# The last pieces of a token mix spread over more blocks of the up projection, and the down weights loaded in five parts

## The chip, the cores and the metric

The kernel runs on the 8 cores of one Trainium2 chip, each with its own engines: TensorE (PE), VectorE (DVE), ScalarE (ACT), GpSimd (POOL) and SyncE (SP, which only issues transfers). Each engine works through its own list of instructions in order, and semaphores order the engines among one another. The metric is the device time of the slowest core in microseconds (us). Cores 0 to 3 are one die, 4 to 7 the other.

## The reference, cut to what matters

One layer: a token mix with two kinds of linear recurrence, then a feed-forward part with a causal convolution of width 3 over positions.

```python
h = _rmsnorm(x, w_norm1[l])
mix, sa, sb = _token_mix(h, pos, s_a[l], s_b[l], w_in[l], ...)
    # per head: readout o, normed, times silu(g); concatenated; o @ w_out
x = x + mix
h = _rmsnorm(x, w_norm2[l])
up = h @ w_up                                   # 1024 -> 2 * 2816
ext = concatenate([buf, up], axis=1)
c = conv_b + sum(ext[:, j:j + nt] * conv_w[j] for j in range(3))
u, g = split(c, 2, axis=-1)
x = x + (silu(g) * u) @ w_down                  # 2816 -> 1024
y = _rmsnorm(x, w_norm_f)
```

Eight prompts of 2048 positions and 128 samples of 8 positions are computed, and the new recurrent and convolution states are returned.

## The kernel before

Each core takes one prompt, 16 pieces of 128 positions, and 16 samples, which make one more piece of 128 rows, number 16. The kernel has two phases. In the first, steps 0 to 16 each take a piece through the input projection, the scores, the readout (`Po`, `so`), the state update (`Pu`, `Sadd`), the moments of the readouts (`stats` on VectorE, eleven small instructions `mvp` on POOL), the normed readouts (`onx`, eight ScalarE instructions, one per head), their gating (`ogx` on VectorE), their transposes (`Pog`, copied back by `ogTx` on ScalarE), the output projection (`Py`, 16 matmuls), the residual (`x1x`), squares and normed rows (`sq2`, `rs2`, `xn2x`), their transposes (`T2`) and the copy to the feed-forward's input (`h2x`). Pieces trail behind by one to three steps, so when the last step ends, pieces 14, 15 and 16 are unfinished.

The second phase has four stages of four prompt pieces (512 positions). A stage runs 22 up blocks c and then the down matmuls. A block is two halves f of 8 matmuls (lines 1148 to 1164), gate first, each into one of four PSUM banks, f % 4. For each half ScalarE copies the bank with the third tap of the convolution (line 1465) and the last two columns (1470), VectorE adds the other two taps (1801, 1804), and behind the pair ScalarE takes silu (1435) and POOL the product into actT (782). TensorE may overwrite a bank when VectorE is done with it (`e.wait_ge(d_cv, f - 3)`), and ScalarE may overwrite a cc buffer when POOL's product two blocks back is done.

The seam lies in the first stage. Behind its block c each engine runs its own `tail(c)` with what is left of pieces 14 to 16. So the order of all of it is written out by hand, once per engine: in the TensorE, ScalarE, VectorE and POOL functions a `tail` lists which step stands behind which block.

The down weights Wfo (22 slices of 1024 columns) lie where buffers of the token mix lay: slices 0 to 5 over qkT, ktok and vv, 6 to 8 over the gates sg, 9 to 12 over scores and state copies, 13 to 18 over og, ogT, work buffers and oS, 19 to 21 over xn2, h2st and a state buffer. The up weights of blocks 18 to 21 (`Wfi[:, 16:20]`) lie over the output projection's weights and wait for its last matmul (`t_y` of 34). All these loads are issued by POOL in its tail, on one queue, and cast from f32 to bf16 on the way. `Pdn` waits at the first slice of each part. In the first stage the down matmuls go over slices 0 to 12 for three results and then over 13 to 21.

Of the kernel before, what the change touches and what calls it, by code (L numbers as in the profile page):

```python
# [48 lines left out]
def build_program():  # L49
# [285 lines left out]
    with contextlib.ExitStack() as stack:  # L335
        def sem(name):
            return stack.enter_context(nc.semaphore(name))
# [5 lines left out]
        l_win = [sem("l_win%d" % i) for i in range(8)]  # L343
        l_wout, l_wnf = sem("l_wout"), sem("l_wnf")
        l_wfi = [sem("l_wfi%d" % i) for i in range(10)]
        l_wfo = [sem("l_wfo%d" % i) for i in range(3)]
        l_sin, o_sin = [sem("l_sin%d" % i) for i in range(3)], [sem("o_sin%d" % i) for i in range(3)]
        l_sc, o_sc = [sem("l_sc%d" % i) for i in range(2)], [sem("o_sc%d" % i) for i in range(2)]
        o_x1 = [sem("o_x1_%d" % i) for i in range(4)]
# [185 lines left out]
        def pool(e):  # L535
# [11 lines left out]
            def load_wfo(j, ca, cb):  # L547
                e.dma_start(out=Wfo[:, ca:cb], in_=w_fo_d[:, ca:cb], max_dma_last_dim=8192).then_inc(l_wfo[j], 16)
# [57 lines left out]
            def mvp(k):  # L606

                m = mv[k % 2]
                te = tab[:, 16:24] if k == 16 else tab[:, 8:16]
                b6 = m[:, 0:48].rearrange("p (h c) -> p h c", c=6)  # L610
                sm, df, vr, nh, s2 = pw[:, 0:8], pw[:, 8:16], pw[:, 16:24], pw[:, 24:28], pw[:, 28:32]
                e.wait_ge(d_mv, k + 1)
                if k >= 2:
                    e.wait_ge(a_on, k - 1)
                e.tensor_tensor(out=sm, in0=b6[:, :, 1], in1=b6[:, :, 4], op=ALU.add)
                e.tensor_tensor(out=df, in0=b6[:, :, 1], in1=b6[:, :, 4], op=ALU.subtract)
                k_ = own.mark(e.tensor_tensor(out=vr, in0=b6[:, :, 2], in1=b6[:, :, 5], op=ALU.add))
# [12 lines left out]
                e.wait_ge(p_mv, k + 1)  # L630
                e.tensor_tensor(out=m[:, 56:60], in0=nh, in1=m[:, 52:56], op=ALU.mult).then_inc(p_nm, 1)
# [47 lines left out]

            def tail(c):  # L680

                if c == 2:
                    rs2(14)
                    mvp(15)
                elif c == 4:
                    mvp(16)
                elif c == 6:
                    rs2(15)
                elif c == 8:

                    e.wait_ge(t_o, 16)
                    e.wait_ge(t_u, 16)
                    load_wfo(0, 0, 6)
                elif c == 9:
                    e.wait_ge(t_y, 34)
                    e.dma_start(out=Wfi[:, 16:20].rearrange("p c k a f -> p c (k a f)"), in_=w_fi_d[:, 18:22],
                                max_dma_last_dim=8192).then_inc(l_wfi[9], 16)
                    e.wait_ge(d_og, 17)
                    load_wfo(1, 6, 13)
                elif c == 10:  # L700
                    rs2(16)
                elif c == 13:
                    e.wait_ge(t_xn2, 17)
                    e.wait_ge(o_h2, 16 * 12)
                    e.wait_ge(o_sin[2], 16 * n_sin(2))
                    load_wfo(2, 13, 22)

            def yrs(r):
                e.wait_ge(a_ysq, r + 1)
# [86 lines left out]
        def tensor(e):  # L796
# [302 lines left out]
            def tail(c):  # L1099

                if c == 0:
                    Psc(16)
                    Pog(14)
                elif c == 1:
                    Py(14, 0)
                    Py(14, 1)
                    Pu(15)
                elif c == 2:
                    Po(15)
                elif c == 4:  # L1110
                    T2(14)
                elif c == 5:
                    Pog(15)
                elif c == 6:
                    Py(15, 0)
                    Py(15, 1)
                elif c == 8:
                    Pog(16)
                elif c == 9:
                    T2(15)  # L1120
                    Py(16, 0)
                    Py(16, 1)
                elif c == 12:
                    T2(16)

            def Pdn(s, ti, hf, nd, c):

                n = DOWN[s][ti]
                if nd == 0 and c in (0, 6, 13):
                    e.wait_ge(l_wfo[(0, 6, 13).index(c)], 16)  # L1130
# [87 lines left out]
        def scalar(e):  # L1218
# [72 lines left out]
            def onx(k):  # L1291
                m = mv[k % 2]
                e.wait_ge(p_nm, k + 1)
                if k >= 1:
                    e.wait_ge(t_og, k)
                else:
                    e.wait_ge(d_kT, 3)
                for h in range(8):
# [6 lines left out]
                ins.then_inc(a_on, 1)  # L1305

            def ogTx(k):
                e.wait_ge(t_og, k + 1)
# [91 lines left out]
            def tail(c):  # L1400

                if c == -1:
                    for u in units(16):
                        rets(u)
                elif c == 0:
                    ogTx(14)
                elif c == 2:
                    sq2(14)
                elif c == 3:
                    onx(15)  # L1410
                    xn2x(14)
                elif c == 5:
                    ogTx(15)
                    onx(16)
                elif c == 6:
                    sq2(15)
                elif c == 7:
                    xn2x(15)
                elif c == 8:
                    ogTx(16)  # L1420
                elif c == 10:
                    sq2(16)
                elif c == 11:
                    xn2x(16)

            def silu(f):
# [76 lines left out]
        def vector(e):  # L1503
# [246 lines left out]
            def tail(c):  # L1750

                if c == -1:
                    ogx(14)
                elif c == 0:
                    mask(16)
                elif c == 1:
                    x1x(14)
                    Sadd(15)
                elif c == 2:
                    stats(15)  # L1760
                elif c == 3:
                    stats(16)
                elif c == 4:
                    ogx(15)
                    h2x(14)
                elif c == 6:
                    ogx(16)
                    x1x(15)
                elif c == 9:
                    h2x(15)  # L1770
                elif c == 10:
                    x1x(16)
                elif c == 12:
                    h2x(16)

            def products(q):
# [154 lines left out]
```

## Time and profile before

| | us |
|---|---|
| median of 3 runs (982.72 to 983.46) | 983.24 |
| the profiled execution | 988.64 |
| its span (slowest core, core 2) | 987.1 |
| spans of the eight cores | 972.3 to 987.1 |
| TensorE busy on core 2 | 913.6 (93%) |
| VectorE, ScalarE, POOL busy on core 2 | 628.0, 508.7, 375.2 |

The profiled execution is one run of its own. A timeline line merges equal instructions that follow one another: its start, the time from the first's start to the last's end, the engine and line, what was read and written, and how many there were; in brackets stands how long the engine stood idle before it and who released it. A matmul of 512 columns is listed with 0.38 us but the next starts 0.216 us after it at the full clock, since they overlap. Granted clock 1.00 is 2.4 GHz.

### The profile page before, as it was taken

What the parts mean: (1) busy time and instruction counts of PE and PEld (TensorE: products, weight loads), DVE (VectorE), ACT (ScalarE), POOL (GpSimd) and SP (SyncE); (2) the same over time, 40 slices, a digit from 0 to 9 for tenths busy, and PEclk for the clock granted to TensorE, in tenths of its full rate; (3) what the DMA queues carried; (4) which work ended last, traced back from release to release, by engine and by line L of the source; (5) the groups of instructions that cost most, each with busy time, mean ns of one, the idle gap of its engine ahead of it and who ended that gap; (6) DMA issues with size and microseconds to landing.
All of it is one profiled execution on the core that took longest, in us unless ns stands there. A gap on an engine that the chain in (4) does not pass through costs nothing.

```text
span 987.1 us, 20157 instructions; the slowest of 8 cores (972.3 to 987.1 us)
## 1 busy us (share of the span) xinstructions
PE 913.6 (93%) x5948; PEld 486.5 (49%) x6000; DVE 628.0 (64%) x1091; ACT 508.7 (52%) x1137; POOL 375.2 (38%) x725
## 2 busy tenths in 40 slices
PE   2977999999999999987999999999999999999996
PEld 2634665555555555643434444444444444444443
DVE  1744667767777777747567326888268882688822
ACT  3233666666677777565645204666145661456610
POOL 5015455555444444463333103444134441344410
PEclk9987999999999999998888888899999999999999
DMA  8994325232333223499399522001130011300012
GB/s 168 170 199 137 91 91 133 91 101 102 100 102 101 102 101 101 119 168 189 93 165 201 120 86 86 6 8 49 43 129 12 7 49 43 112 26 6 7 43 106
DMA packets 33128, 92.83 MB, mean 94 GB/s; under 512 B 3456, under 2 KB 9856, under 8 KB 33024
## 3 DMA queue, kind: packets, MB, share of 16 engines
q1 hardware_dynamic: 25632, 63.77, 19.0%
q0 software_dynamic: 7392, 27.79, 17.3%
q8 instruction: 52, 0.85, 0.4%
q14 instruction: 52, 0.43, 0.1%
HBM read 88.68 MB, written 30.65 MB: 121 GB/s over the span
## 4 chain that ended last, share of the span: by engine, by line
PE 58%; ACT 14%; DVE 10%; issue 9%; POOL 5%; DMA 2%; ACTq 1%; DVEq 0%; POOLq 0%; SPq 0%
PE ps L1164 18%; PE ps L1139 17%; PE ps L834 10%; PE ps L1002 5%; DVE cc L1801 3%; ACT og L1303 3%; DVE cc L1804 2%; PE ps L826 2%; ACT cc L1465 2%; DMA RA_win<-w_in 2%; ACT og L1301 2%; ACT ff L1243 1%; PE ps L1179 1%; ACT qkT L1289 1%; PE ps L959 1%
## 5 line engine op out<-in xcount | busy, mean ns | idle before, releaser
L1164 PE MATMUL ps<-h2T,RA_wfi 128*128 128x512 bf16 x1280 | 303.2, 396 | 3.5 <-DVE cc L1804 3.5
L1164 PEld LDWEIGHTS ps<-h2T,RA_wfi 128*128 128x128 bf16 x1280 | 126.2, 101 | 159.6 <-issue 60.8
L834 PE MATMUL ps<-RA_win,hT 128*128 128x512 bf16 x784 | 183.9, 386 | 2.0 <-issue 0.4
L1139 PE MATMUL ps<-Wfo,actT 128*128 128x512 bf16 x688 | 159.3, 394 | 1.0
L1801 DVE SCALAR_TENSOR_TENSOR cc<-ps,convw,cc 128x511 f32<-128x511 f32 x176 | 131.2, 746 | 45.0 <-ACT carry L1470 44.3
L1465 ACT ACTIVATE cc<-ps,convw 128x512 f32<-128x512 f32 x176 | 133.7, 779 | 44.1 <-PE ps L1164 41.3
L1804 DVE SCALAR_TENSOR_TENSOR cc<-ps,convw,cc 128x510 f32<-128x510 f32 x176 | 131.7, 748 | 19.7 <-DVE cc L1801 1.8
L782 POOL TENSOR_TENSOR actT<-cc,sgl 128x512 bf16<-128x512 f32 x88 | 103.3, 1174 | 82.1 <-DVE cc L1804 66.7
L834 PEld LDWEIGHTS ps<-RA_win,hT 128*128 128x128 bf16 x816 | 78.6, 99 | 85.2 <-issue 6.3
L1139 PEld LDWEIGHTS ps<-Wfo,actT 128*128 128x128 bf16 x704 | 70.7, 101 | 88.9 <-issue 27.0
L1435 ACT ACTIVATE sgl<-cc 128x512 bf16<-128x512 f32 x88 | 55.4, 630 | 102.3 <-POOL cc L763 90.1
L1832 DVE TENSOR_TENSOR X<-ps,X 128x512 f32<-128x512 f32 x34 | 23.2, 690 | 117.9 <-PE ps L1139 117.9
L1499 ACT ACTIVATE xj<-X 128x1024 bf16<-128x1024 f32 x17 | 18.0, 1057 | 140.9 <-DVE X L1832 140.9
L763 POOL TENSOR_TENSOR cc<-cc,hl 128x2 f32<-128x2 f32 x132 | 25.9, 196 | 132.9 <-DVE cc L1804 132.9
L1002 PE MATMUL ps<-RA_wout,ogT 128*128 128x512 bf16 x269 | 62.2, 385 | 8.0 <-ACT ogT L1313 7.9
L1620 DVE TENSOR_TENSOR scm<-ps,cbf 128x1024 bf16<-128x1024 f32 x16 | 19.6, 1224 | 66.3 <-PE ps L946 66.3
L710 POOL TENSOR_SCALAR st<-st 128x1 f32<-128x1 f32 x17 | 3.2, 190 | 141.0 <-ACT xj L1499 141.0
L1002 PEld LDWEIGHTS ps<-RA_wout,ogT 128*128 128x128 bf16 x272 | 25.8, 98 | 44.0 <-issue 19.1
L815 PE MATMUL ps<-hT,RA_win 128*128 128x128 bf16 x544 | 35.1, 226 | 4.2 <-ACT sg L1270 2.4
L585 POOL TENSOR_SCALAR st<-st 128x1 f32<-128x1 f32 x14 | 2.8, 197 | 92.7 <-ACT xn L1225 92.7
L826 PE MATMUL ps<-hT,RA_win 128*128 128x128 bf16 x544 | 34.3, 223 | 2.5 <-DMA RA_win<-w_in 2.5
L815 PEld LDWEIGHTS ps<-hT,RA_win 128*128 128x128 bf16 x544 | 32.7, 101 | 6.5 <-issue 6.5
(178 smaller groups left out, 1340.9 us busy)
## 6 DMA issues: line engine op xcount, KB each, us to landing
X<-x SPq DMA_DIRECT2D x18, 512.0 KB, 4.9
x1s<-X SPq DMA_DIRECT2D x17, 512.0 KB, 3.1
X<-x1s SPq DMA_DIRECT2D x17, 512.0 KB, 3.4
y<-X SPq DMA_DIRECT2D x17, 512.0 KB, 2.6
RA_win<-w_in POOLq DMA_DIRECT2D x8, 1024.0 KB, 27.7
Sin<-ss SPq DMA_DIRECT2D x16, 512.0 KB, 5.1
nss<-Sin SPq DMA_DIRECT2D x16, 512.0 KB, 4.3
RA_wfi<-w_fi POOLq DMA_DIRECT2D x8, 1024.0 KB, 22.0
```

The lines of the kernel that those rows point to most:

```text
L782: e.tensor_tensor(out=actT[:, c, :], in0=cc[f % 4][:], in1=sgl[j % 2][:], op=ALU.mult).then_inc(p_act, 1)
L815: ins = e.matmul(quarter(fbank(i), h), lhsT=Win[:, FA, k, h * 128:(h + 1) * 128], rhs=hT[i % 3][:, k, :], start=k == 0, stop=k == 7)
L826: ins = e.matmul(quarter(qbank(i), h), lhsT=Win[:, QA, k, h * 128:(h + 1) * 128], rhs=hT[i % 3][:, k, :], start=k == 0, stop=k == 7)
L834: ins = e.matmul(bank(bk), lhsT=hT[i % 3][:, k, :], rhs=Win[:, m, k, :], start=k == 0, stop=k == 7)
L1002: ins = e.matmul(bank(O0 + hf), lhsT=ogT[:, j, :], rhs=Wout[:, j, hf * 512:(hf + 1) * 512], start=j == 0, stop=j == 7)
L1139: return e.matmul(bank(dbank(nd)), lhsT=lhs, rhs=Wfo[:, c, hf * 512:(hf + 1) * 512], start=c == 0, stop=c == 21)
L1164: ins = e.matmul(bank(f % 4), lhsT=w, rhs=h2T[:, :, k, :], start=k == 0, stop=k == 7)
L1303: ins = e.activation(out=og[:, h, :], in_=src, func=AF.Identity, scale=m[:, 48 + h:49 + h], bias=m[:, 52 + h:53 + h])
L1435: e.activation(out=sgl[j % 2][:], in_=cc[f % 4][:], func=AF.Silu).then_inc(a_sgl, 1)
L1465: e.activation(out=cv[:], in_=up, func=AF.Identity, scale=convw[:, 88 + gft:89 + gft], bias=convw[:, 132 + gft:133 + gft]).then_inc(a_cv, 1)
L1801: k = own.mark(e.scalar_tensor_tensor(out=cv[:, 1:512], in0=up[:, 0:511], scalar=w1, in1=cv[:, 1:512], op0=ALU.mult, op1=ALU.add))
L1804: e.scalar_tensor_tensor(out=cv[:, 2:512], in0=up[:, 0:510], scalar=w0, in1=cv[:, 2:512], op0=ALU.mult, op1=ALU.add).then_inc(d_cv, 1)
```

## The change

Four edits, all in the seam:

- The steps of pieces 14 to 16 stand behind other blocks. On TensorE the last step was behind block 12 and is now behind block 16; `Pog(14)` goes from behind block 0 to behind block 1, the last output projection `Py(16)` from block 9 to 12. The other engines' tails follow.
- `onx` can be called for a part of the heads; for pieces 15 and 16 heads 0 to 3 and 4 to 7 now stand behind different blocks.
- The down weights come in five loads in place of three: slices 0 to 5 and 9 to 12 behind block 4, 6 to 8 behind block 10, 13 to 18 behind block 12, 19 to 21 behind block 16. Before, 0 to 5 were behind block 8, 6 to 12 behind 9, 13 to 21 behind 13.
- The last up weights are issued behind block 12, before behind block 9.

```diff
@@ POOL: tail(c)
-                if c == 2:
+                if c == 3:
                     rs2(14)
+                elif c == 4:
                     mvp(15)
-                elif c == 4:
-                    mvp(16)
-                elif c == 6:
-                    rs2(15)
-                elif c == 8:
                     e.wait_ge(t_o, 16)
                     e.wait_ge(t_u, 16)
                     load_wfo(0, 0, 6)
-                elif c == 9:
+                    load_wfo(1, 9, 13)
+                elif c == 5:
+                    mvp(16)
+                elif c == 10:
+                    rs2(15)
+                    e.wait_ge(d_og, 17)
+                    load_wfo(2, 6, 9)
+                elif c == 12:
                     e.wait_ge(t_y, 34)
                     e.dma_start(out=Wfi[:, 16:20]..., in_=w_fi_d[:, 18:22], ...)
-                    e.wait_ge(d_og, 17)
-                    load_wfo(1, 6, 13)
-                elif c == 10:
+                    load_wfo(3, 13, 19)
+                elif c == 13:
                     rs2(16)
-                elif c == 13:
+                elif c == 16:
                     e.wait_ge(t_xn2, 17)
                     ...
-                    load_wfo(2, 13, 22)
+                    load_wfo(4, 19, 22)
@@ TensorE: tail(c), its steps by block
-    0: Psc(16) Pog(14)   1: Py(14) Pu(15)   2: Po(15)   4: T2(14)   5: Pog(15)   6: Py(15)
-    8: Pog(16)   9: T2(15) Py(16)   12: T2(16)
+    0: Psc(16)   1: Pog(14)   2: Py(14) Pu(15)   4: Po(15)   6: T2(14)   8: Pog(15)   9: Py(15)
+    11: Pog(16)   12: Py(16)   13: T2(15)   16: T2(16)
@@ ScalarE: tail(c), its steps by block
-    0: ogTx(14)   2: sq2(14)   3: onx(15) xn2x(14)   5: ogTx(15) onx(16)   6: sq2(15)
-    7: xn2x(15)   8: ogTx(16)   10: sq2(16)   11: xn2x(16)
+    0: ogTx(14)   3: sq2(14)   4: xn2x(14)   5: onx(15, range(4))   6: onx(15, range(4, 8))
+    7: ogTx(15)   8: onx(16, range(4))   9: onx(16, range(4, 8))   10: sq2(15) ogTx(16)
+    11: xn2x(15)   13: sq2(16)   14: xn2x(16)
@@ VectorE: tail(c), its steps by block
-    0: mask(16)   1: x1x(14) Sadd(15)   2: stats(15)   3: stats(16)   4: ogx(15) h2x(14)
-    6: ogx(16) x1x(15)   9: h2x(15)   10: x1x(16)   12: h2x(16)
+    0: mask(16)   2: x1x(14) Sadd(15)   4: stats(15)   5: stats(16)   6: h2x(14)   7: ogx(15)
+    9: x1x(15)   10: ogx(16)   12: x1x(16)   13: h2x(15)   16: h2x(16)
```

The three tables stand for the `elif c == ...` lines of the tails. `Pdn` waits at slices 0, 6, 9, 13 and 19 for parts 0, 2, 1, 3 and 4.

## Rows read from the trace of the kernel before

**Rows 1.** Spans and mean granted TensorE clock of the cores: cores 2 and 5.

```profile
core 2: 987.1 us, clock 0.953
...
core 5: 980.3 us, clock 0.977
```

**Rows 2.** Core 2: a window's columns as in rows 4; the page's clock slices.

```profile
500.00:520.00 20.00, 18.48 (x78) 7.80 (x76) 14.58 (x20) 11.11 (x25) 5.17 (x6) 0.81 1.02 191
...
PEclk9987999999999999998888888899999999999999
```

**Rows 3.** TensorE's timeline, core 5: start, us, engine, line, operation, count, [idle before, releaser].

```profile
431.96 3.61 PE L1164 MATMUL ps<-h2T,W 128*128 128x512 bf16 x16 [0.17 <-ACT sg L1270]
...
439.12 0.61 PE L990 MATMUL ps<-cbf,og 128*128 128x128 bf16 x8 [3.10 <-DVE og L1645]
...
464.95 1.01 PE L982 MATMUL ps<-cbf,xn 128*128 128x128 bf16 x8 [6.08 <-ACT xn L1323]
...
487.79 5.30 PE L1164 MATMUL ps<-h2T,RA_wfi 128*128 128x512 bf16 x16 [2.44 <-DVE cc L1804]
...
511.11 0.61 PE L982 MATMUL ps<-cbf,xn 128*128 128x128 bf16 x8 [3.00 <-ACT xn L1323]
...
511.55 31.24 PE L1164 MATMUL ps<-h2T,RA_wfi 128*128 128x512 bf16 x144
...
542.63 8.58 PE L1139 MATMUL ps<-Wfo,actT 128*128 128x512 bf16 x39
...
559.58 31.85 PE L1139 MATMUL ps<-Wfo,actT 128*128 128x512 bf16 x137 [8.38 <-DMA Wfo<-w_fo]
...
591.27 3.62 PE L1164 MATMUL ps<-h2T,W 128*128 128x512 bf16 x16
```

**Rows 4.** Windows, core 5: stretch, us, busy of PE, PEld, DVE, ACT, POOL; clock, DMA share, GB/s.

```profile
430.00:478.00 48.00, 38.28 (x219) 18.93 (x217) 26.34 (x47) 28.39 (x66) 22.96 (x49) 0.93 1.03 190
...
478.00:498.00 20.00, 16.98 (x83) 7.67 (x81) 13.62 (x20) 11.85 (x26) 5.37 (x7) 0.91 0.07 28
...
498.00:558.00 60.00, 50.20 (x238) 22.68 (x236) 38.36 (x52) 28.80 (x63) 18.08 (x18) 0.96 1.02 199
```

**Rows 5.** POOL's timeline, core 5: issues of down and of the last up weights.

```profile
494.65 0.86 POOL L548 DMA_DIRECT2D Wfo<-w_fo  x1
...
499.05 0.81 POOL L696 DMA_DIRECT2D RA_wfi<-w_fi  x1
```

**Rows 6.** DMA issues, core 5: count, KB each, us from issue to landing.

```profile
RA_wfi<-w_fi POOLq DMA_DIRECT2D x1, 2048.0 KB, 27.4
...
Wfo<-w_fo POOLq DMA_DIRECT2D x1, 1536.0 KB, 15.6
```

**Rows 7.** Timeline, core 5: one half of block 10, from matmul to VectorE.

```profile
497.58 10.52 PE L1164 MATMUL ps<-h2T,RA_wfi 128*128 128x512 bf16 x48
...
499.62 0.78 ACT L1465 ACTIVATE cc<-ps,convw 128x512 f32<-128x512 f32 x1 [2.56 <-PE ps L1164]
...
500.57 0.75 DVE L1801 SCALAR_TENSOR_TENSOR cc<-ps,convw,cc 128x511 f32<-128x511 f32 x1 [1.65 <-ACT carry L1470]
...
501.42 0.75 DVE L1804 SCALAR_TENSOR_TENSOR cc<-ps,convw,cc 128x510 f32<-128x510 f32 x1
```

**Rows 8.** Timeline, core 5: POOL's moments and ScalarE's readouts behind them.

```profile
456.04 0.20 POOL L615 TENSOR_TENSOR pw<-mv 128x8 f32<-128x8 f32 x1
...
460.82 1.14 ACT L1301 ACTIVATE og<-ps,mv 128x128 bf16<-128x128 f32 x4 [3.19 <-POOL mv L631]
...
461.84 1.52 ACT L1303 ACTIVATE og<-ps,mv 128x128 bf16<-128x128 f32 x4
...
463.21 1.19 ACT L1323 ACTIVATE xn<-X,st 128x1024 bf16<-128x1024 f32 x1
```

**Rows 9.** TensorE's timeline, core 2: the down matmuls of the first stage.

```profile
549.86 46.12 PE L1139 MATMUL ps<-Wfo,actT 128*128 128x512 bf16 x172
```

**Rows 10.** POOL's timeline, core 5: issues near the start.

```profile
16.67 2.94 POOL L539 DMA_DIRECT2D RA_win<-w_in  x4
```

More of the change, by code:

```diff
@@ L345, in build_program @@
         l_wfi = [sem("l_wfi%d" % i) for i in range(10)]
-        l_wfo = [sem("l_wfo%d" % i) for i in range(3)]
+        l_wfo = [sem("l_wfo%d" % i) for i in range(5)]
         l_sin, o_sin = [sem("l_sin%d" % i) for i in range(3)], [sem("o_sin%d" % i) for i in range(3)]
@@ L1102, in tail @@
                     Psc(16)
+                elif c == 1:
                     Pog(14)
-                elif c == 1:
+                elif c == 2:
                     Py(14, 0)
@@ L1107, in tail @@
                     Pu(15)
-                elif c == 2:
+                elif c == 4:
                     Po(15)
-                elif c == 4:
+                elif c == 6:
                     T2(14)
-                elif c == 5:
+                elif c == 8:
                     Pog(15)
-                elif c == 6:
+                elif c == 9:
                     Py(15, 0)
                     Py(15, 1)
-                elif c == 8:
+                elif c == 11:
                     Pog(16)
-                elif c == 9:
-                    T2(15)
+                elif c == 12:
                     Py(16, 0)
                     Py(16, 1)
-                elif c == 12:
+                elif c == 13:
+                    T2(15)
+                elif c == 16:
                     T2(16)
@@ L1128, in Pdn @@
                 n = DOWN[s][ti]
-                if nd == 0 and c in (0, 6, 13):
-                    e.wait_ge(l_wfo[(0, 6, 13).index(c)], 16)
+                if nd == 0 and c in (0, 6, 9, 13, 19):
+                    e.wait_ge(l_wfo[{0: 0, 6: 2, 9: 1, 13: 3, 19: 4}[c]], 16)
                 if n == 16:
@@ L1289, in qkx, with onx @@
                     e.activation(out=qkT[:, :, 4:8, :], in_=src.rearrange("p (a h) t -> p a h t", a=2), func=AF.Copy).then_inc(a_qk, 1)
-            def onx(k):
+            def onx(k, heads_=range(8)):
                 m = mv[k % 2]
[L1293 to L1298, printed above, removed]
+                if 0 in heads_:
+                    e.wait_ge(p_nm, k + 1)
+                    if k >= 1:
+                        e.wait_ge(t_og, k)
+                    else:
+                        e.wait_ge(d_kT, 3)
+                for h in heads_:
                     src = quarter(O0 + h // 4, h % 4) if k < 16 else oS[:, h, :]
@@ L1304, in onx @@
                                            bias=m[:, 52 + h:53 + h])
-                ins.then_inc(a_on, 1)
+                if 7 in heads_:
+                    ins.then_inc(a_on, 1)
             def ogTx(k):
@@ L1406, in tail @@
                     ogTx(14)
-                elif c == 2:
+                elif c == 3:
                     sq2(14)
-                elif c == 3:
-                    onx(15)
+                elif c == 4:
                     xn2x(14)
                 elif c == 5:
+                    onx(15, range(4))
+                elif c == 6:
+                    onx(15, range(4, 8))
+                elif c == 7:
                     ogTx(15)
-                    onx(16)
-                elif c == 6:
+                elif c == 8:
+                    onx(16, range(4))
+                elif c == 9:
+                    onx(16, range(4, 8))
+                elif c == 10:
                     sq2(15)
-                elif c == 7:
+                    ogTx(16)
+                elif c == 11:
                     xn2x(15)
-                elif c == 8:
-                    ogTx(16)
-                elif c == 10:
+                elif c == 13:
                     sq2(16)
-                elif c == 11:
+                elif c == 14:
                     xn2x(16)
@@ L1755, in tail @@
                     mask(16)
-                elif c == 1:
+                elif c == 2:
                     x1x(14)
                     Sadd(15)
-                elif c == 2:
+                elif c == 4:
                     stats(15)
-                elif c == 3:
+                elif c == 5:
                     stats(16)
-                elif c == 4:
+                elif c == 6:
+                    h2x(14)
+                elif c == 7:
                     ogx(15)
-                    h2x(14)
-                elif c == 6:
+                elif c == 9:
+                    x1x(15)
+                elif c == 10:
                     ogx(16)
-                    x1x(15)
-                elif c == 9:
+                elif c == 12:
+                    x1x(16)
+                elif c == 13:
                     h2x(15)
-                elif c == 10:
-                    x1x(16)
-                elif c == 12:
+                elif c == 16:
                     h2x(16)
```

## The prediction

> **What bounds the kernel now.** I read the spans of the cores first. The profiled execution took 988.64 us around a span of 987.1 on core 2, so 1.5 lies outside the span. Core 2 ran the stretch around the seam at a granted clock of 0.81 [rows 1, 2], between its two levels of 1.2 and 2.4 GHz; core 5 ran it at the upper level but for short drops, 0.91 to 0.96 on the mean [rows 4]. The median of the runs shown is 983.24: that fits core 5 (980.3 and 1.5 make 981.8), not core 2. So I work on core 5 (core 1 has the same span), take the difference off the median, and do core 2 as a check.
>
> Second, TensorE's timeline through the seam on core 5 [rows 3]. It starts up block 0 at 431.96, the down matmuls at 542.63, the next up stage at 591.27: 110.7 and 48.6 us. In the first part it waits six times, 15.6 us together (3.10 for the gated readouts of piece 14, 6.08 for the normed rows of 14, 2.44 for a bank, 3.00 for the normed rows of 16, the other two 0.96). After the waits it is slow for a while: the 16 matmuls at 487.79 take 5.30 where others take 3.61. In the down part it does 39 matmuls, waits 8.38 for a transfer into Wfo, and does the other 137 in 31.85 where 137 at 0.216 make 29.6.
>
> Third, the DMA share by stretch [rows 4]: 1.03 until 478, 0.07 from 478 to 498, 1.02 from 498 to 558. The transfers are the reason for the 8.38, and they are late because 20 us were left unused: the first down weights are issued only at 494.65 [rows 5].
>
> **The paces.** One block is 16 matmuls, 3.45 us (48 in 10.52); a half of it starts every 1.73. ScalarE can evict a half 2.04 after it starts (497.58 to 499.62), VectorE starts 0.95 later and its second instruction 0.85 after that [rows 7]; TensorE may reuse the bank 0.9 after the latter's start (its 0.75 and a hand-over). A half costs VectorE 1.5, a block ScalarE some 2.2. POOL's eleven small instructions for the moments take 4.78 until ScalarE starts the readouts (456.04 to 460.82); four readouts take 1.02, the other four 1.37 (461.84 to 463.21) [rows 8]. VectorE's pieces of the mix are 0.7 (gating) to 1.7 us (moments) long, ScalarE's squares and normed rows 1.1 each. I laid the new order out by hand, each instruction at the later of its engine's and its wait's time; what comes out where something is late:
>
> **Blocks 0 to 7.** The readout transposes of piece 14 go behind block 1, so its 3.5 us of matmuls cover the 3.10. But block 2 now wants bank 0, which VectorE frees at 441.7, and TensorE is there at 439.8: wait 1.9. Then nothing is late: moments of piece 15 are taken by VectorE at 460.3 behind block 4, POOL does its eleven instructions from 462.1 to 466.7, and ScalarE stands before the first four readouts until 466.9. TensorE has blocks 5 to 7 and the transposes of piece 14 until 467.7, whose normed rows are there at 461.3 and not behind a stalled readout: the 6.08 is gone.
>
> **Blocks 8 to 12.** ScalarE evicts block 6 from 467.9 (first half of readouts before it), VectorE frees its bank at 470.6, so block 8 waits 2.9. Behind POOL's moments stand the two weight issues (0.8 each), product 5 (468.3) and the moments of 16 (until 474.1); ScalarE asks for product 5 only at 473.2, so the issues cost nothing. The second half of readouts runs 471.1 to 472.5, block 7 is evicted and finished by VectorE behind it, gating is at 476.5, and the transposes of 15, for which TensorE is ready at 474.0, wait until 477.3: 3.3. The transposes of 16 wait 1.6 (491.6 to 493.15). Blocks 13 to 17 have no wait; x1, squares and normed rows of 15 and 16 lie beside them. Block 18 could start at 518.7; in the trace it starts at 511.55 and five blocks of 3.47, 528.9 [rows 3]. So the order alone gives 10.1 us. It includes the slow matmuls of before; a slow stretch of the clock after the waits of 2.9 and 3.3 adds 1.7 to block 9, and the bank and readout waits behind it take up nearly all of that.
>
> **The weights.** Wfo 0 to 6 and 9 to 13 (2560 KB) are issued at some 467, when the queue is still busy until 478, and fill the idle 20 us (1536 KB took 15.6 from issue on an empty queue, of it 12.3 moving, since nothing moves until 498 [rows 4, 6], so 2560 KB want 20.5): landed by 498. Wfo 6 to 9 is issued at 494.6 and lands by 504. The last up weights (2048 KB) wait for the last output projection, now at block 12: TensorE ends it at 500.5, POOL is through product 12 at 504.7. Before, it was issued at 499.05 and was moving from 510.3 (494.65 and 15.6) to 526.5 (499.05 and 27.4), 16.2 us [rows 5, 6]. Now it finds an empty queue: 504.7, 3.3 to the first packet, 16.4: 524.4. Bounds: the last part of Wfo before, 2304 KB, moved in 16.0 (543.4 to 559.4), 14.2 for 2048, and core 0 had its first packet 1.4 after the issue: 520.3. An issue one block late is 528. I take 524.4, nearest to its own row. So block 18 waits 5.7, and of the 10.1 some 4.4 is left; a slow stretch after the wait costs 1.5 (those of before cost 1.7 at 487.79 and 2.2 at 559.58 [rows 3], and this one falls on blocks that also hide some of it). Blocks 18 to 21 end at 524.4 + 13.8 + 1.5 = 539.7, against 542.63: 2.9 won.
>
> The Trainium skill (DMA: Bandwidth & Descriptors, Where 436 GB/s comes from) puts a core's share of HBM at some 358 GB/s. An estimate by that page: 2048 KB as written are 4.2 MB read, 11.7 us and 2 fixed, landed at 518.4 and no wait at block 18. The trace moved 199 GB/s with the engines' share at 1.02 [rows 4], so I leave it out of the sum; it stands with rival A.
>
> The down matmuls then run from 539.7. Wfo 13 to 19 is issued at 506, lands 12.3 behind the up weights at 536.7, wanted at 548.1. Wfo 19 to 22, issued at 520.8, is 6.2 of its own and up to 6 of row loads later, 543 to 549, wanted at 549.4: no wait, a margin of nothing to 6. Without the 8.38 and the slow stretch 176 matmuls take 38.0: they end at 577.7 against 591.27. **Sum: 2.9 + 10.6 = 13.5 us.** Core 5 would span 966.8, 968.3 with the 1.5; off the median, 983.24 - 13.5 = 969.7. Later stages are unchanged and start that much earlier. The two semaphores cost nothing.
>
> Check on core 2 at 0.81: a matmul is 0.263 (176 in 46.1). The block waits are nearly the same until block 8, then TensorE is the slow one: block 18 at 524.3, the weights landed at 523, up ends at 541.1 against 549.86 [rows 9]. It never waited for Wfo. It gains 8.5, and an execution set by it takes 980.
>
> **Rivals.** A, the full gain: the last up weights land by 519 and no wait takes the place of the old ones. Up ends at 532.6, down at 570.6: 20.7 less, 962.5. For it: nothing else is in the queue. Against: 16.2 us for these bytes.
>
> B, more is given back: the hand-laid order misses hand-overs on ScalarE, which is now asked in three places (blocks 5, 7, 10) to wait for POOL or TensorE before it evicts. Each 2 us lost before block 12 also moves the issue of the up weights: 4 us there, and 3 for the last weights in the down part, leave 6.5: 976.7. For it: a late instruction of ScalarE already cost 6.08 and 3.00. Against: the eviction has 3 half blocks of cover.
>
> C, the clock: two cores held at 0.81 set the time, 980. The Trainium skill (TensorE: Matmul & The Clock Gate, Seeing it yourself) says that a third core of a die with dense matmuls brings the whole die to a lowered clock; denser seams would invite that. Here cores of the same die differ, and core 2 was back at 1.00 later, in its densest stages [rows 2]; by that rule the trace does not agree.
>
> D, slower: the weights issued at block 4 are more than the queue takes, and POOL stands at the second issue until the first has landed, at 490 (478 and 12.3). Product 5 is then done at 492.6, and ScalarE, which asks for it at 473.2, evicts the second half of block 7 19.4 us later. Everything behind it moves by that, the issue of the up weights to 524, their landing to 543.8; up ends at 559.1, down at 597.1, 5.8 later than now: 989. It decides from 13.5 us of standing on. Against: POOL issued four loads behind four others in 2.94 us at the start [rows 10].
>
> E, no difference: POOL stands for some 12 to 15 us in the same place, and the time comes out within 2 us of now.
>
> **How the numbers follow.** Forecast 0.52 (966 to 974), A 0.14, B 0.16, C 0.06, D 0.08, E 0.04. No change within 0.2% (2 us, about what a measurement of this kernel can tell). Faster is all of the first four: 0.88; same 0.04 and the edge of D, 0.05; slower 0.07. The range of 8 in 10 leaves out the far end of A, D and E and some of C: 962 to 980.
>
> **What would show it.** Right: TensorE's six waits become four of 1.5 to 3.5 before block 12, one of some 6 for the transfer into the up weights at block 18, none for Wfo; the DMA share from 478 to 498 is near 1. Wrong: waits over 4 at blocks 8 or 9 (B), a wait for Wfo in the down part (B), no wait at block 18 (A), POOL's issues over 1 us (D).

## The result and the profile after

The changed kernel takes 969.75 us (median of 4 runs, 968.67 to 970.64) where the kernel before takes 982.98 (982.49 to 983.46, 4 runs on the same chip): ratio 0.9865, interval 0.9848 to 0.9882, 13.2 us less. The forecast was 969.7. The profiled execution took 969.37 around a span of 967.8 on core 2. One remark for reading the numbers below: the kernel before also has executions of 987 to 990 in which one or two pairs of cores run at a mean clock of 0.95, its profile [rows 1] among them, and the ratios of the experiments go by all of its executions up to 990 on the same chip, so differences in us are taken from executions, or cores, at full clock.

The spans come first: core and us, and the mean granted clock.

```profile
core 2: 967.8 us, clock 0.986
...
core 5: 959.9 us, clock 0.987
core 6: 967.8 us, clock 0.983
core 7: 960.5 us, clock 0.985
```

No core is held at a lower clock as core 2 was in [rows 1, 2]. Cores 5 and 7 are 6 and 7 us shorter than their neighbours 4 (965.7) and 6. The kernel before had such a spread too (974.2 and 980.3 on cores 4 and 5, 977.7 and 972.3 on 6 and 7); the forecast worked with one core and has nothing on it.

TensorE's timeline of the changed kernel on core 2 (start, us, engine, line, operation, count, idle before and releaser), to be read against [rows 3], which are of core 5, the core at full clock in the profile before:

```profile
431.04 3.61 PE L1168 MATMUL ps<-h2T,W 128*128 128x512 bf16 x16 [0.17 <-ACT sg L1274]
...
440.79 3.61 PE L1168 MATMUL ps<-h2T,RA_wfi 128*128 128x512 bf16 x16 [1.79 <-DVE cc L1817]
...
469.57 5.30 PE L1168 MATMUL ps<-h2T,RA_wfi 128*128 128x512 bf16 x16 [2.66 <-DVE cc L1817]
476.29 0.61 PE L992 MATMUL ps<-cbf,og 128*128 128x128 bf16 x8 [1.42 <-DVE og L1656]
...
492.26 0.61 PE L992 MATMUL ps<-cbf,og 128*128 128x128 bf16 x8 [1.54 <-DVE og L1656]
...
514.31 3.62 PE L1168 MATMUL ps<-h2T,RA_wfi 128*128 128x512 bf16 x16
524.67 15.71 PE L1168 MATMUL ps<-h2T,RA_wfi 128*128 128x512 bf16 x64 [6.74 <-DMA RA_wfi<-w_fi]
540.21 38.15 PE L1143 MATMUL ps<-Wfo,actT 128*128 128x512 bf16 x176
578.20 3.62 PE L1168 MATMUL ps<-h2T,W 128*128 128x512 bf16 x16
```

Read it as the history of one engine. The up blocks begin at 431.04 and the down matmuls at 540.21: 109.2 us, where it was 110.7. The down matmuls run through to 578.20 in 38.0 with no wait, where it was 48.6 with the wait of 8.38. So the stretch is 147.2 long and was 159.3. The six waits of before are four short ones (1.79, 2.66, 1.42, 1.54), all ahead of block 12, and one of 6.74 at block 18, for the transfer of the last up weights. Behind that one 64 matmuls take 15.71; at the pace of the 176 they would take 13.9.

The same two places on core 5:

```profile
516.84 15.66 PE L1168 MATMUL ps<-h2T,RA_wfi 128*128 128x512 bf16 x64 [2.66 <-DMA RA_wfi<-w_fi]
532.33 38.15 PE L1143 MATMUL ps<-Wfo,actT 128*128 128x512 bf16 x176
```

Its first up block is at 427.31, 3.7 ahead of core 2's, and its up part is 105.0 long, 4.1 less, for the wait at block 18 is 2.66 and not 6.74. The two make the 7.9 between the spans. Cores 0 and 3 wait 3.50 and 3.60 there, core 7 waits 2.43, core 6 6.72, and cores 1 and 4 wait 6.81.

POOL's issues on core 2, to be read against [rows 5]; and windows of core 2, columns as in [rows 4]:

```profile
466.05 1.60 POOL L548 DMA_DIRECT2D Wfo<-w_fo  x2 [0.36 <-issue]
...
503.73 0.81 POOL L699 DMA_DIRECT2D RA_wfi<-w_fi  x1
```

```profile
478.00:498.00 20.00, 18.46 (x92) 8.47 (x91) 13.17 (x19) 14.16 (x34) 5.28 (x6) 1.00 0.97 184
...
518.00:540.00 22.00, 15.33 (x64) 6.57 (x65) 13.93 (x19) 9.92 (x23) 5.59 (x6) 0.84 1.03 199
```

The two early issues take 1.60 together: POOL does not stand. The 20 us that had a DMA share of 0.07 now have 0.97. And from 518 to 540 the queue is full at the same 199 GB/s as before, while TensorE is busy for 15.3 of 22 us: here it waits for bytes. The last down slices came with little to spare (core 2; count, KB, us from issue to landing):

```profile
Wfo<-w_fo POOLq DMA_DIRECT2D x1, 1024.0 KB, 27.5
```

They were issued at 520.03 and landed at 547.5. TensorE wants them 45 matmuls into the down part, at 549.9, so 2.4 us were left.

### The profile page after: what moved, and what is told of

The parts are those of the page before. It is cut to its first block, busy times and chain, and to the rows that moved or that the text cites. A ratio compares the mean times of both kernels' runs of the same rounds, so it can differ in the third digit from the quotient of the medians.

```text
span 967.8 us, 20213 instructions; the slowest of 8 cores (959.9 to 967.8 us)
## 1 busy us (share of the span) xinstructions
PE 892.4 (92%) x6000; PEld 480.1 (50%) x6000; DVE 625.3 (65%) x1091; ACT 506.5 (52%) x1137; POOL 377.5 (39%) x727
## 4 chain that ended last, share of the span: by engine, by line
PE 47%; ACT 16%; DVE 14%; issue 11%; POOL 5%; DMA 5%; ACTq 1%; DVEq 0%; POOLq 0%; SPq 0%
PE ps L1143 17%; PE ps L836 10%; PE ps L1168 7%; DVE cc L1814 5%; PE ps L1004 4%; DVE cc L1817 4%; ACT cc L1476 3%; ACT og L1308 3%; PE ps L828 2%; DMA RA_wfi<-w_fi 2%; DMA RA_win<-w_in 2%; ACT og L1306 2%; ACT ff L1247 1%; ACT ccS L1495 1%; ACT qkT L1293 1%
## 5 line engine op out<-in xcount | busy, mean ns | idle before, releaser
L1168 PE MATMUL ps<-h2T,RA_wfi 128*128 128x512 bf16 x1280 | 290.8, 382 | 17.9 <-DVE cc L1817 11.1
L1168 PEld LDWEIGHTS ps<-h2T,RA_wfi 128*128 128x128 bf16 x1280 | 122.1, 98 | 166.0 <-issue 31.8
L836 PE MATMUL ps<-RA_win,hT 128*128 128x512 bf16 x816 | 189.1, 383 | 0.0
L1143 PE MATMUL ps<-Wfo,actT 128*128 128x512 bf16 x704 | 152.8, 379 | 0.0
L1476 ACT ACTIVATE cc<-ps,convw 128x512 f32<-128x512 f32 x176 | 132.9, 779 | 16.9 <-PE ps L1168 16.6
```

The costliest lines, as they stand in the source:

```text
L836: ins = e.matmul(bank(bk), lhsT=hT[i % 3][:, k, :], rhs=Win[:, m, k, :], start=k == 0, stop=k == 7)
L1168: ins = e.matmul(bank(f % 4), lhsT=w, rhs=h2T[:, :, k, :], start=k == 0, stop=k == 7)
L1476: e.activation(out=cv[:], in_=up, func=AF.Identity, scale=convw[:, 88 + gft:89 + gft], bias=convw[:, 132 + gft:133 + gft]).then_inc(a_cv, 1)
```

## The experiments

**The base.** The changed kernel again, beside the later ones.

> The changed kernel again, beside the next three on the same chip: 969 to 970.5, and on TensorE the waits of before: 1.8 at block 2, 2.7 at block 8, 1.4 and 1.5 at the transposes of 15 and 16, 2.4 to 6.8 at block 18.

Measured: 969.82 (969.04 to 970.29), ratio 0.9874 (0.9859 to 0.9889), with the waits expected (2.28 to 6.76 at block 18), but 3.11 for the readouts of piece 15 on core 0.

**The loads alone.** The order of before, with the down weights in five loads as early as that order allows.

```diff
                 elif c == 4:
                     mvp(16)
+                    e.wait_ge(t_o, 16)
+                    e.wait_ge(t_u, 16)
+                    load_wfo(0, 0, 6)
+                    load_wfo(1, 9, 13)
                 elif c == 6:
                     rs2(15)
-                elif c == 8:
-                    e.wait_ge(t_o, 16)
-                    e.wait_ge(t_u, 16)
-                    load_wfo(0, 0, 6)
+                    e.wait_ge(d_og, 17)
+                    load_wfo(2, 6, 9)
...
-                    e.wait_ge(d_og, 17)
-                    load_wfo(1, 6, 13)
+                    load_wfo(3, 13, 19)
...
-                    load_wfo(2, 13, 22)
+                    load_wfo(4, 19, 22)
```

> The steps of pieces 14 to 16 stand where they stood before the change; only the down weights come in the five parts, slices 0 to 5 and 9 to 12 behind block 4, 6 to 8 behind block 6, 13 to 18 behind block 9, 19 to 21 behind block 13. Theory T (the loads in the idle 20 us of the queue carry most of the gain, 8.4 of waiting and 2.2 of slow clock in the down part, and the new order gives back most of its own): the up part is as before, no wait for Wfo, 10.6 us less than before, ratio 0.989, 972.4. Rival R (the new order carries the gain, and the early loads only go with it): 3 us or less, ratio 0.997 or more.

Measured: 971.96 and 972.49, ratio 0.9847 (0.981 to 0.9884); two further executions had cores 6 and 7 at a mean clock of 0.95 and took 988.15 and 988.52. TensorE's timeline on core 1:

```profile
464.25 1.01 PE L982 MATMUL ps<-cbf,xn 128*128 128x128 bf16 x8 [6.00 <-ACT xn L1323]
...
511.27 32.36 PE L1164 MATMUL ps<-h2T,RA_wfi 128*128 128x512 bf16 x144
543.46 38.15 PE L1139 MATMUL ps<-Wfo,actT 128*128 128x512 bf16 x176
```

The wait of 6.00 for the normed rows stands where it stood, and the wait for Wfo is gone. Against the four executions of before at full clock on that chip (981.66 to 983.51, middle 982.3) the loads alone win some 10 of the 13 us: 972.2, a ratio of 0.990. One part of the expectation missed: the up part is not as before. It is 113.3 long here (first up block at 430.19), 2.6 more; on the eight cores it is 110.7 to 113.6. From 510 to 515 the granted clock of this core was 0.66. By the whole stretch, 151.3 against 159.3, the loads win 8.0, so what they are worth is known to about 2 us.

**The order alone.** The new order, with the down weights in the three loads of before.

```diff
                 elif c == 4:
-                    load_wfo(0, 0, 6)
-                    load_wfo(1, 9, 13)
...
+                elif c == 8:
+                    load_wfo(0, 0, 6)
                 elif c == 10:
-                    load_wfo(2, 6, 9)
...
-                    load_wfo(3, 13, 19)
+                    load_wfo(1, 6, 13)
...
-                    load_wfo(4, 19, 22)
+                    load_wfo(2, 13, 22)
```

> The new order of the steps, with three loads of the down weights: slices 0 to 5 behind block 8, 6 to 12 behind block 12 after the last up weights, 13 to 21 behind block 16. T: the last up weights land when they do in the changed kernel (wait of 6 to 7 at block 18), Wfo 6 to 12 14 us after them and 13 to 21 16 to 18 after that, so the down part waits 9 to 11 with a slow stretch behind it: 0.5 to 2.5 us less than before, 981.5, ratio 0.9985. R: 8 to 12 us less, ratio 0.990.

Measured: 981.93 (median without one execution of 1000.13, which had a pair at 0.95), ratio 0.9955 (0.9931 to 0.9978) to all executions of before; 0.3 below those at full clock. Core 2:

```profile
523.43 15.69 PE L1168 MATMUL ps<-h2T,RA_wfi 128*128 128x512 bf16 x64 [6.64 <-DMA RA_wfi<-w_fi]
538.96 8.58 PE L1143 MATMUL ps<-Wfo,actT 128*128 128x512 bf16 x39
559.63 32.11 PE L1143 MATMUL ps<-Wfo,actT 128*128 128x512 bf16 x137 [12.10 <-DMA Wfo<-w_fo]
```

The down part is reached 1.6 us earlier (109.0 after the first up block), and its wait grows from 8.38 to 12.10, for with this order the second and third load are also issued later, behind blocks 12 and 16 in place of 9 and 13. The order wins nothing while the down weights are what comes last. On top of the five loads it wins the 2.4 us from 972.2 to 969.8 by the times, on two chips, and 4.1 by the stretch (151.3 and 147.2). So the loads are worth 8 to 10 us and the order 2 to 4, and only behind the loads.

**The last up weights in two loads.** The changed kernel; the 2048 KB for blocks 18 to 21 as twice 1024 KB with a semaphore each.

```diff
-                    e.dma_start(out=Wfi[:, 16:20]..., in_=w_fi_d[:, 18:22], ...).then_inc(l_wfi[9], 16)
+                    load_wfi(8)
+                    load_wfi(9)
...
-                            e.wait_ge(l_wfi[min(c // 2, 9)], 16)
+                            e.wait_ge(l_wfi[c // 2], 16)
```

> The changed kernel with the last up weights in two loads of 1024 KB, each waited for by its own two blocks. T (block 18 waits for bytes, not for the issue): the first half lands at half the time, 8 us sooner, so the wait of 6.7 and the slow stretch of 1.7 go from block 18; but the last down slices land no sooner (the DMA share of core 2 is at 1.0 until 546) and are then wanted at 541.6, so 3 to 5 us of it come back as a wait for slices 19 to 21: 965 to 967, ratio to before 0.983. Rival 1, nothing comes back: 961.4, ratio 0.978. Rival 2, the wait is the start of the load and not its bytes: as the changed kernel, 0.9865.

Measured: 964.64, 965.86 and 966.53, ratio 0.9786 (0.9749 to 0.9822) to all executions of before, and 0.983, as expected, to the middle of those at full clock. Core 2:

```profile
530.58 9.88 PE L1143 MATMUL ps<-Wfo,actT 128*128 128x512 bf16 x45
543.55 30.12 PE L1143 MATMUL ps<-Wfo,actT 128*128 128x512 bf16 x131 [3.09 <-DMA Wfo<-w_fo]
```

The first up block is at 429.73 here, so the up part is 100.9 long and was 109.2, 8.3 less; but the time is only 3.9 lower. A wait of 3.09 for slices 19 to 21 has appeared, and the 131 matmuls behind it take 30.12 where they take 28.43 at full clock (on core 4 of the same run, behind a wait of 1.02). On cores 0, 3 and 6 that wait is 0 to 0.4, and their spans are 956 to 957 against 963. So the 6.74 at block 18 was a real cost, and what takes its place is the next transfer.

**Readouts undivided.** The two halved readouts whole again, behind blocks 5 and 8.

```diff
                 elif c == 5:
-                    onx(15, range(4))
-                elif c == 6:
-                    onx(15, range(4, 8))
+                    onx(15)
...
-                    onx(16, range(4))
-                elif c == 9:
-                    onx(16, range(4, 8))
+                    onx(16)
```

> The changed kernel with the readouts of pieces 15 and 16 undivided, behind blocks 5 and 8. T: ScalarE stands for POOL's moments either way, so the wait of block 8 grows by the 1.4 of the second half (2.7 to 4.1) and the wait for the gated readouts of 15 shrinks by as much; after that only the arrival of the up weights counts: within 0.5 us of the changed kernel, ratio to before 0.9865 to 0.987. Rival (the halves are what keeps the banks free): 1.5 to 3 us slower than the changed kernel, ratio 0.988 to 0.990.

Measured: 970.38 (970.26 to 971.44), ratio 0.983 to all executions of before and 0.988 to those at full clock; 0.6 above the changed kernel, which was measured on another chip at 968.67 to 970.64. Core 2:

```profile
468.10 6.50 PE L1168 MATMUL ps<-h2T,RA_wfi 128*128 128x512 bf16 x16 [4.03 <-DVE cc L1813]
...
491.40 1.01 PE L992 MATMUL ps<-cbf,og 128*128 128x128 bf16 x8 [2.54 <-DVE og L1652]
```

The wait at block 8 goes from 2.66 to 4.03, the matmuls behind it from 5.30 to 6.50, and the wait for the gated readouts of piece 16 from 1.54 to 2.54. The last up weights are issued 75.1 us after the first up block, and were at 72.7. On three of the four cores that waited longest for them, the stretch to the next up stage is 149.3 to 150.0 long, and was 147.1 to 147.5. So in the seam the halves are worth some 2 us, which is the rival's size and not the 0.5 of the expectation. The times do not settle it: they overlap, and the cores that set them began the up blocks at 426.6 to 430.8 here and at 429.0 to 431.0 in the changed kernel's profile.

**The first readout undivided, one block later.** From the timeline I had concluded that the eviction of block 6 stands behind the first half of the readouts, and that taking it out of the way would win the 2.66.

```diff
-                elif c == 5:
-                    onx(15, range(4))
                 elif c == 6:
-                    onx(15, range(4, 8))
+                    onx(15)
```

> The changed kernel with the readouts of piece 15 undivided behind block 6 (before, halves behind 5 and 6). Theory T (block 8 waits because ScalarE stands for POOL's moments before it evicts block 6): the wait of 2.7 at block 8 and the slow stretch behind it go, the transposes of 15 then wait 3.5 in place of 1.4 but start 2.5 sooner, and so does everything behind them, the issue of the last up weights too: 2.5 us less than the changed kernel, 967.2. Rival (the time is set by the bytes of the transfers and not by when the up weights are issued): block 18 starts when it did, within 0.5 us of the changed kernel.

Measured: 969.52 (969.4 to 969.55), ratio 0.9869 (0.9854 to 0.9884); the same. Core 1, TensorE's timeline and a window (columns as above):

```profile
466.84 3.61 PE L1168 MATMUL ps<-h2T,RA_wfi 128*128 128x512 bf16 x16 [0.48 <-DVE cc L1815]
474.66 1.01 PE L992 MATMUL ps<-cbf,og 128*128 128x128 bf16 x8 [4.21 <-DVE og L1654]
475.46 5.71 PE L1168 MATMUL ps<-h2T,RA_wfi 128*128 128x512 bf16 x16
...
491.63 0.61 PE L992 MATMUL ps<-cbf,og 128*128 128x128 bf16 x8
...
524.28 15.53 PE L1168 MATMUL ps<-h2T,RA_wfi 128*128 128x512 bf16 x64 [6.98 <-DMA RA_wfi<-w_fi]
```

```profile
474.00:478.00 4.00, 3.34 (x14) 1.75 (x15) 0.58 (x2) 2.18 (x5) 1.52 (x1) 0.50 1.06 205
```

My theory fell. The wait at block 8 did go, down to 0.48, but the wait for the gated readouts of piece 15 rose from 1.42 to 4.21. Its transposes still start 1.1 us sooner, 44.2 after the first up block in place of 45.3. Behind the longer wait the clock stood at 0.50, its lower level, and the transposes and block 9 take 2.5 us more (1.01 and 5.71, were 0.61 and 3.62). So the transposes of piece 16 come 61.1 after the first up block, and came at 61.2, and the issue of the last up weights 72.6 after it, and came at 72.7. Core 6 shows both limits at once:

```profile
473.70 4.52 PE L1168 MATMUL ps<-h2T,RA_wfi 128*128 128x512 bf16 x16
...
489.26 0.61 PE L992 MATMUL ps<-cbf,og 128*128 128x128 bf16 x8 [0.68 <-DVE og L1654]
```

Its block 9 was slow for a shorter time, and TensorE then waited 0.68 for the gated readouts of piece 16, at 60.5 after its first up block; its up weights were issued at 72.0. So the edit had 0.7 us to give, set by the next link of the same chain, and on the other cores the slow stretch behind the longer wait took it.

**Slices 15 to 18 loaded earlier.** With the up weights in two loads, and slices 15 to 18 of the down weights issued behind block 10, ahead of them.

```diff
                 elif c == 10:
                     load_wfo(2, 6, 9)
+                    load_wfo(5, 15, 19)
...
-                    load_wfo(3, 13, 19)
+                    load_wfo(3, 13, 15)
```

> The changed kernel with the last up weights in two loads and slices 15 to 18 of the down weights moved from behind block 12 to behind block 10, where the queue stood idle for 4 us; slices 13 and 14 stay. T: the first half of the up weights lands some 4 us later than with the split alone, still by block 18; the queue ends some 4 us sooner, so the wait of 3.0 for slices 19 to 21 and its slow stretch of 1.6 go: 961.5 to 962.5, against 965.9 with the split alone. Rival (the order of the loads only moves the wait): a wait of 2 to 4 at block 18 or 20, 965 to 967.

Measured: 966.11 (964.9 to 966.98), ratio 0.9834 (0.982 to 0.9847). Cores 1 and 4:

```profile
519.23 7.07 PE L1169 MATMUL ps<-h2T,RA_wfi 128*128 128x512 bf16 x32 [1.40 <-DMA RA_wfi<-w_fi]
...
521.72 15.66 PE L1169 MATMUL ps<-h2T,RA_wfi 128*128 128x512 bf16 x64 [3.98 <-DMA RA_wfi<-w_fi]
537.21 38.15 PE L1144 MATMUL ps<-Wfo,actT 128*128 128x512 bf16 x176
```

No core waits in the down part any more; six wait 1.40 to 3.98 at block 18 or 20 in its place (cores 1 and 7 at both), and the time is that of the kernel with the up weights in two loads (965.9, on another chip). The order of these loads moved the wait and did not shorten it: the rival held.

**Both.** That kernel with the undivided readout behind block 6.

```diff
-                elif c == 5:
-                    onx(15, range(4))
                 elif c == 6:
-                    onx(15, range(4, 8))
+                    onx(15)
```

> Both of the last two. T: no wait for a transfer is left, so the 2.5 us of the undivided readouts pass to the end: 959 to 960. Rival: TensorE comes sooner than the bytes, and the 2.5 turn into a wait at block 18 or for the last slices: 961.5 to 963.

Measured: 966.72 (965.79 to 966.72), ratio 0.9836 (0.9823 to 0.985). Theory and rival both missed, by 7 us and by 4. After the two runs before it this is no surprise: neither edit made the transfers end sooner.

**SyncE's loads held back.** If bytes are the bound, transfers that nobody needs yet are the ones to move. The first of these two kernels holds the load of the next stage's activations; the second holds two of the three loads of x1 as well. Both have the up weights in two loads, which ran again beside them.

```diff
                     e.wait_ge(t_up, 44 * (s + 1))
                     e.wait_ge(o_h2, 16 * 12)
+                    if s == 0:
+                        e.wait_ge(l_wfo[4], 16)
```

```diff
-            for r in range(3):
-                load_r(r)
+            load_r(0)
+            e.wait_ge(l_wfo[3], 16)
+            load_r(1)
+            load_r(2)
```

> The kernel with the last up weights in two loads, unchanged, as the base of the two that hold SyncE's loads back: 965 to 966.5, with a wait of about 3 for slices 19 to 21 of the down weights on at least one core.

> The kernel with the last up weights in two loads, and SyncE's load of the next stage's activations (h2T, 1024 KB, there issued at 530.9 on core 2) held until the last piece of the down weights has landed. Theory T (what the down blocks wait for is bytes: the transfers issued around 522 to 531 share the path with the down weights): in the profile with two loads the wait for slices 19 to 21 was 3.0 to 3.1 on cores 1, 2 and 5, 2.3 on core 7, and 0 to 1.0 on the others, whose spans were 4 to 7 us shorter. With 1024 KB less in the way the wait falls to below 1.5 on the cores that had 3, and the stretch at half clock behind it (some 1.6) goes too: about 963. The next stage starts with its activations there, as h2T then lands some 16 us after 545, before the up blocks of 573. Rival R (the down weights wait for their own queue's order only, and SyncE's transfers run beside them at no cost): wait 3.0 and 965.9 as before. It would be slower, over 967, if h2T landed after the down blocks' end and the next stage waited for it.

> As the one with h2T held back, and two of SyncE's three loads of x1 (512 KB each, there issued at 522.3 to 524) held until the slices 13 to 18 of the down weights have landed, so that some 2048 KB in all are out of the way of the down weights. Theory T (bytes): no wait for down weights on any core, the spans of all cores come within 3 us of the shortest ones (956 to 957) and the time is 960 to 962. Rival R (bytes of SyncE cost nothing): 965.9 with the wait of 3.0. Rival S (the two cores of a pair split the path unevenly whatever is in it): the wait shrinks on one core of each pair and stays above 2 on the other, about 965.

Measured: base 964.99 (964.88 to 965.81, ratio 0.9761, 0.9744 to 0.9778); the activations held back 964.25 and 965.68 (ratio 0.9759, 0.9735 to 0.9782); both held back 962.55 (961.89 to 964.68, ratio 0.9737, 0.9713 to 0.9762). The ratios are to executions of before of 987.5 to 989.6, which all had pairs at 0.95; so these three are to be compared with each other. The wait in the down part: base, core 3; activations held back, core 7; both held back, core 1 (its first row is SyncE's queue).

```profile
543.74 29.86 PE L1143 MATMUL ps<-Wfo,actT 128*128 128x512 bf16 x131 [2.96 <-DMA Wfo<-w_fo]
```

```profile
544.56 30.12 PE L1145 MATMUL ps<-Wfo,actT 128*128 128x512 bf16 x131 [3.29 <-DMA Wfo<-w_fo]
```

```profile
523.63 14.66 SPq L500 DMA_DIRECT2D X<-x1s  x3
...
542.79 28.43 PE L1147 MATMUL ps<-Wfo,actT 128*128 128x512 bf16 x131 [1.10 <-DMA Wfo<-w_fo]
```

For the activations no cost shows, in two executions: that load is issued at some 530, behind the last down weights, and waits of 3.29, 2.09, 1.87 and 1.28 remain. The loads of x1, issued at some 519 to 524, ahead of or with them, do cost: with 1024 KB of them held (the row of SyncE shows the three issues drawn out over 14.66 us) the waits are 0.78 to 1.62 on four cores and none on the others, and the matmuls behind run at full clock. So bytes count where they stand ahead of, or beside, the load that is waited for, and both theories were half right: no wait everywhere was too much, and 965.9 was too high. This is the best version I ran: 2.4 us below its base, which stood 4 to 5 below the changed kernel (on other chips).

## Why the prediction was right, and where it missed

**The two gains.** The sum was 2.9 in the up part and 10.6 in the down part. Core 2 shows 1.5 (109.2 against 110.7) and 10.6 (38.0 against 48.6), against core 5 of before. Core 5 against itself shows 5.7 and 10.6, but it is no longer among the slowest, and since the slowest core sets the time, 12.1 of the stretch counts. The spans agree: 980.3 [rows 1] and 967.8, 12.5 less; the medians differ by 13.2. That the forecast of 969.7 and the 969.75 agree to 0.1 is luck: the stretch gained 1.4 less than forecast, and the medians differ by 1.1 more than the stretch, which the forecast did not have. The two one-sided kernels bear out that the loads are the larger part (8 to 10 and 2 to 4).

**Order by hand.** Waits of 1.9, 2.9, 3.3 and 1.6 were forecast; 1.79, 2.66, 1.42 and 1.54 came. The third missed: I put the slow stretch of the clock on block 9, and it fell on block 8, which took 5.30. The sum was not hurt, for the reason I gave (the waits behind take it up), and two cores of the last kernel show it side by side:

```profile
469.38 5.30 PE L1172 MATMUL ps<-h2T,RA_wfi 128*128 128x512 bf16 x16 [2.67 <-DVE cc L1821]
476.11 0.61 PE L996 MATMUL ps<-cbf,og 128*128 128x128 bf16 x8 [1.44 <-DVE og L1660]
...
469.13 3.61 PE L1172 MATMUL ps<-h2T,RA_wfi 128*128 128x512 bf16 x16 [2.64 <-DVE cc L1821]
475.85 0.61 PE L996 MATMUL ps<-cbf,og 128*128 128x128 bf16 x8 [3.11 <-DVE og L1660]
```

The upper two rows are core 1, the lower two core 2: 1.69 us more in the block, 1.67 less in the wait behind it. Block 18 could start 86.9 us after the first up block; 86.75 was forecast.

**The wait at block 18.** This is the term that was mis-sized. The last up weights were forecast to land 19.7 after the issue (3.3 and 16.4) on every core. The issue came as forecast, 72.7 behind the first up block. The landing was 20.7 to 20.8 after it on cores 1, 2, 4 and 6 and 16.4 to 17.6 on the others, so the wait was 6.7 to 6.8 on the cores that set the time and 2.4 to 3.6 on the others, and not 5.7; and the slow clock behind it cost 1.8 and not 1.5. That is the 1.4 us by which the up part gained less. The term that the sum put at nothing, the last down slices, held by 2.4 us; the two loads of up weights used that margin up and showed the wait.

**The rivals.** A (no wait at block 18, 962.5) fell: the shortest wait there on any core was 2.43, and 2.28 in the second profile. By the Trainium skill (DMA: Bandwidth & Descriptors, Where 436 GB/s comes from), which puts a core's share of HBM at some 358 GB/s, the weights would have landed 13.7 after the issue, an estimate by that page; the trace does not agree, with 16.4 to 20.8 at a DMA share of 1.03. B's mechanism, a wait over 4 at block 8 or 9 and one for Wfo, did not show in the changed kernel; with the readouts undivided the wait at block 8 did pass 4. C: no execution of the changed kernel had a core at a lowered clock, so my check on core 2 (a gain of 8.5, 980) was never put to the test. D and E fell with the 1.60 us of POOL's two issues; the queue took them while it was busy (a DMA share of 1.00 from 464 to 470 on core 2).

## What to carry to other kernels

Before moving work into an idle transfer window, look for what the window holds back: here five earlier loads gave 8 to 10 us, and reordering the compute alone 0.3, since the work that it advanced met the same late transfer. In this full queue the wait moved with the order of the loads and got shorter only by fewer bytes ahead of it (split the load that is waited for; hold back loads that nobody needs yet). And before removing a wait, look at the next wait for the same chain: what can be won is only what that one leaves (0.7 of 2.5 us here), and the wait that grows in its place can bring a slow stretch with it. Last, measure a seam by the stretch from its first to its last instruction on the slow cores and not by the total alone, since the cores of one execution enter it up to 5.8 us apart (425.7 and 431.5 with the activations held back).

## What the runs showed of the hardware

**Pairs of cores.** From issue to landing, the same 2048 KB took two distinct times. Core 6 and core 7 of the changed kernel (count, KB, us to landing):

```profile
RA_wfi<-w_fi POOLq DMA_DIRECT2D x1, 2048.0 KB, 20.7
...
RA_wfi<-w_fi POOLq DMA_DIRECT2D x1, 2048.0 KB, 16.4
```

It is so in all four pairs (17.5 and 20.8, 20.7 and 17.6, 20.8 and 16.6, 20.7 and 16.4), and again in the second profile of the same kernel (20.7 and 16.2, 20.3 and 17.3, 20.2 and 17.1, 17.4 and 20.3), where in two of the pairs the other core is the slow one. In each of these eight pairs the slow core is the one that issued later after its own start. The Trainium skill (HBM Reference, Specifications (TRN2)) says that the two cores of a domain share its bandwidth and that, with both streaming, "each gets about the 358 GB/s share"; the trace agrees that the cores go by pairs, but not that both get the same at a given moment. That the earlier one holds its transfer time at the later one's expense is my reading; no run separated it from another cause.

**The clock after a wait.** In the down part the matmuls behind the nine waits of 2.09 to 3.29 were slow for a while (131 in 29.86 to 30.12; behind the 3.09 the granted clock was 0.57 from 543.5 to 547.5), those behind waits of 0.34 to 2.00 were not (28.43). At block 8 nearly the same wait (2.67 and 2.64) was followed once by a slow block and once by none, in the rows above, and the 3.10 at 439.12 [rows 3] was followed by a block of 3.62 at a clock of 1.00. So a wait of 2 to 3 us cost 1.7 us on top or nothing, and its length alone does not tell which.

**The lowered pairs.** In the profile before, the lowered clock goes by pairs of cores: from 500 to 520 it is 0.81 on cores 2 and 3 and 1.00 on cores 0 and 1 of the same die. On two of the three chips of the experiments the kernel before had one to three such pairs, at a mean of 0.93 to 0.96, in 16 of its 20 executions, on the third in none. Of the 21 executions there of kernels with the new order and the five loads none had one, but four had all cores of a die at 0.81 to 0.93 (1019 to 1092 us). With the loads alone it was 2 of 4, and these took what the kernel before takes with such a pair; with the order alone 1 of 8. So whether the whole change avoids the lowering or did not meet it stays open, and so does what sets it off: nothing was run for it.
